# Where VectorE's routing, decision and dot-product work stands among the slabs of a PEER retrieval stage

## What was changed

In the lead, routing of block 0 takes one step a slab over 16 slabs (before: 16 steps over 13 slabs, then the decisions in slabs 13 to 15). Its decisions move to slabs 16 to 19, and the table rows for the gathers to slab 19 (before: 18). The next scores are loaded three weight loads later, and ScalarE's exponential stands behind three more slabs. Dots in the lead begin at k = 5 with one a slab (before: k = 3, two in every fourth). In the tiles the decisions stand behind the slab's rest instead of ahead of it. The gate slabs of tiles 0 to 2 take dots as 1, 1, 1, 2 (before 1, 2, 1, 2), those of tile 3 take 2 or 3 in turn (before 2). Counted out:

| dots | lead | each of tiles 0 to 2 | tile 3 | tail |
|---|---|---|---|---|
| before | 16 | 26 | 34 | 0 |
| after | 11 | 22 | 42 | 9 |

```diff
 # SyncE
                 quad(Q_U + LEAD // 8)
+                for b in range(3):
+                    lin.load(sp, Q_U + LEAD // 8 + 1, b)
                 scores(1)
-                run(sp, Q_U + LEAD // 8 + 1, Q_U + LEAD // 4, quad)
+                lin.load(sp, Q_U + LEAD // 8 + 1, 3)
+                run(sp, Q_U + LEAD // 8 + 2, Q_U + LEAD // 4, quad)
...
 # ScalarE
                 run(act, Q_U, Q_U + LEAD // 8, quad)
-                act.wait_ge(s("softmax_in"), 1)
-                nc.scalar.activation(pick[:, 2, :], pick[:, 2, :], ACT.Exp).then_inc(s("softmax_exp"), 1)
                 for half in (0, 1):
                     act.wait_ge(s("h_turned"), 1)
                     nc.scalar.activation(h_tok[:, half * 512:half * 512 + 512], ps_h[:, half, :], ACT.Copy).then_inc(s("h_tok"), 1)
-                run(act, Q_U + LEAD // 8, QA - 2, quad)
-                quad(QA - 2)
+                for b in range(3):
+                    column(Q_U + LEAD // 8, b)
+                act.wait_ge(s("softmax_in"), 1)
+                nc.scalar.activation(pick[:, 2, :], pick[:, 2, :], ACT.Exp).then_inc(s("softmax_exp"), 1)
+                column(Q_U + LEAD // 8, 3)
+                run(act, Q_U + LEAD // 8 + 1, QA - 1, quad)
                 quad(QA - 1)
...
 # VectorE, tiles
                     for m in range(SEG):
-                        if m == 0:
-                            decide_first(t + 1)
-                        elif m < 3:
-                            decide_side(t + 1, m - 1)
-                            dot(1)
                         lin.dve_before(dve, *at(t, m), inverse=False)
                         if m < PLAIN:
                             lin.dve_after(dve, *at(t, m))
-                            if m == PLAIN - 1:
+                            if m == 0:
+                                decide_first(t + 1)
+                            elif m < 3:
+                                decide_side(t + 1, m - 1)
+                                dot(1)
+                            else:
                                 decide_last(t)
                             continue
...
-                        dot(TILE_DOTS[m % 4] if more else 2)
+                        dot(TILE_DOTS[m % 4] if more else 2 + m % 2)
                         lin.dve_after(dve, *at(t, m))
-                TILE_DOTS = (1, 2, 1, 2)
+                TILE_DOTS = (1, 1, 1, 2)
                 n = 0
-                ROUTED = LEAD // 2 - 3
 # VectorE, lead
                 for m in range(LEAD // 2):
                     lin.dve_slab(dve, Q_U + m // 4, m % 4, inverse=False)
-                    if m < ROUTED:
-                        for r in range(16 * m // ROUTED, 16 * (m + 1) // ROUTED):
-                            n = route(0, r, n)
-                    elif m == ROUTED:
-                        decide_first(0)
-                    else:
-                        decide_side(0, m - ROUTED - 1)
+                    n = route(0, m, n)
                 n = 0
                 for m in range(LEAD // 2, LEAD):
                     k = m - LEAD // 2
                     lin.dve_slab(dve, Q_U + m // 4, m % 4, inverse=False)
-                    if k == 2:
+                    if k == 0:
+                        decide_first(0)
+                    elif k < 3:
+                        decide_side(0, k - 1)
+                    elif k == 3:
                         normalise(0)
                         table_rows()
                     n = route(1, k, n)
-                    if k >= 3:
-                        dot(2 if k % 4 == 1 else 1)
+                    if k >= 5:
+                        dot(1)
```

## The computation

```python
def _peer(h, wq, keys1, keys2, u_tab, v_tab):
    ...
    def block(xb):                                   # 128 tokens
        q = (xb @ wq).reshape(PEER_BLOCK, PEER_HEADS, PEER_DQ)
        q1, q2 = q[..., :PEER_DQ // 2], q[..., PEER_DQ // 2:]
        s1 = jnp.einsum('nhd,hkd->nhk', q1, keys1).astype(jnp.float32)
        s2 = jnp.einsum('nhd,hkd->nhk', q2, keys2).astype(jnp.float32)
        v1, i1 = lax.top_k(s1, PEER_TOPK)            # 16 of 128
        v2, i2 = lax.top_k(s2, PEER_TOPK)
        cand = (v1[..., :, None] + v2[..., None, :]).reshape(PEER_BLOCK, PEER_HEADS, PEER_TOPK * PEER_TOPK)
        vals, ci = lax.top_k(cand, PEER_TOPK)
        e = jnp.take_along_axis(i1, ci // PEER_TOPK, axis=-1) * N_KEYS + jnp.take_along_axis(i2, ci % PEER_TOPK, axis=-1)
        g = jax.nn.softmax(vals, axis=-1).astype(xb.dtype)
        a = jax.nn.gelu(jnp.einsum('nd,nhkd->nhk', xb, u_tab[e]))
        return jnp.einsum('nhk,nhkd->nd', g * a, v_tab[e])
```

## Where the time went without the edit

| what | value |
|---|---|
| median of 3 executions | 2387.51 us (2385.92 to 2395.13) |
| the profiled execution | 2385.92 us, its span 2384.1 us |
| TensorE busy | 2198.1 us (92%) |
| VectorE busy | 1818.4 us (76%) |
| ScalarE busy | 1257.5 us (53%) |
| GpSimd busy | 431.1 us (18%) |
| first and last matmul of the U slabs | 923.9 us, 1681.9 us |

### One profiled run, no edit

How to read it: one execution, slowest core, us unless ns; L and a number is a source line. 1 busy time by engine, 2 the same in 40 slices (tenths; PEclk the granted TensorE clock), 3 DMA queues, 4 the chain that set the end, 5 groups by cost and what they waited for, 6 DMA issues and landing times. The chain is left out here.

```text
span 2384.1 us, 33549 instructions
## 1 busy us (share of the span) xinstructions
PE 2198.1 (92%) x11984; PEld 1193.9 (50%) x11984; DVE 1818.4 (76%) x3809; ACT 1257.5 (53%) x1695; POOL 431.1 (18%) x395
## 2 busy tenths in 40 slices
PE   6799998898788897999999999999999999999997
PEld 3466666443455565444555554544444444444443
DVE  2576543545576664788999999973899999999999
ACT  1466572324566762553444445766655566555653
POOL 0011110000011120022323232430122222222220
PEclk9799999898798898999999999999999999999999
DMA  9565562000565664477899999897778777887771
GB/s 392 230 210 174 188 222 81 18 18 9 205 214 190 237 231 183 161 231 249 270 349 306 349 304 351 308 352 284 294 289 312 287 294 293 310 300 291 295 285 71
DMA packets 192074, 574.29 MB, mean 241 GB/s; under 512 B 18464, under 2 KB 52032, under 8 KB 184256
## 3 DMA queue, kind: packets, MB, share of 16 engines
q1 hardware_dynamic: 113872, 329.69, 40.1%
q0 software_dynamic: 47104, 167.80, 18.9%
q10 hardware_dynamic: 30960, 75.07, 8.1%
HBM read 455.48 MB, written 117.00 MB: 240 GB/s over the span
## 5 line engine op out<-in xcount | busy, mean ns | idle before, releaser
L297 PE MATMUL u_ps<-h_hi,lin_hi 128*128 128x512 f16 x1024 | 390.4, 381 | 8.9 <-PEq L74 8.9
L297 PE MATMUL u_ps<-h_lo,lin_hi 128*128 128x512 f16 x1024 | 390.2, 381 | 0.0
L297 PE MATMUL u_ps<-h_hi,lin_lo 128*128 128x512 f16 x1024 | 390.1, 381 | 0.0
L279 DVE SCALAR_TENSOR_TENSOR lin_lo<-lin_raw,lin_wsc,lin_hi 128x1024 f16<-128x1024 f32 x132 | 169.4, 1284 | 166.5 <-ACT lin_hi L273 165.7
L1886 POOL DMA_INDIRECT row<-v_dram,picked x128 | 179.1, 1400 | 575.5 <-DVE acc L2517 448.5
L1950 POOL DMA_INDIRECT row<-u_rows_dram,picked x128 | 176.0, 1375 | 527.3 <-DVE dot_junk L2131 354.0
L273 ACT ACTIVATE lin_hi<-lin_raw,lin_wsc 128x1024 f16<-128x1024 f32 x132 | 151.1, 1146 | 192.0 <-DVE lin_wsc L138 142.0
L2388 PE MATMUL ps_w<-oh_turned,oh_buf 128*128 128x128 f16 x1024 | 224.3, 219 | 4.4 <-ACT region L2060 4.3
L2628 PE MATMUL y_ps<-region 128*128 128x512 f16 x512 | 194.0, 379 | 1.4 <-PEq L1890 1.4
L2630 PE MATMUL y_ps<-lin_hi,lin_raw 128*128 128x512 f16 x512 | 194.0, 379 | 0.0
L2630 PE MATMUL y_ps<-region 128*128 128x512 f16 x512 | 194.0, 379 | 0.0
(11 more groups left out here) (397 smaller groups left out, 4448.2 us busy)
## 6 DMA issues: line engine op xcount, KB each, us to landing
lin_raw<-w_all_dram SPq DMA_DIRECT2D x132, 512.0 KB
act_scratch<-activated ACTq DMA_DIRECT2D x128, 256.0 KB
wgt_scratch<-region ACTq DMA_DIRECT2D x64, 512.0 KB, 6.3
region<-v_dram SPq DMA_DIRECT2D x15, 2048.0 KB
oh_buf<-v_dram SPq DMA_DIRECT2D x15, 2048.0 KB
proj<-w_mod_dram SPq DMA_DIRECT2D x16, 1536.0 KB, 13.5
act_buf<-w_all_dram SPq DMA_DIRECT2D x38, 512.0 KB, 4.3
lin_hi<-split_scratch SPq DMA_DIRECT2D x64, 256.0 KB
```

Source lines behind the costliest of these rows:

```text
L279: nc.vector.scalar_tensor_tensor(out=self.lo[b][:], in0=self.raw[b][:], scalar=self.wsc[:, self.col(b)], in1=self.hi[b][:], op0=ALU.mult, ...
L297: last = nc.tensor.matmul(self.ps[b % 2][:, half, 0:ts.stop - ts.start], w_[:, kc, :], x_[:, kc, ts], start=(j == 0 and kc == 0), stop=(j ...
```

## Measured

Change in run time: +1.3%.

| | before | after |
|---|---|---|
| median | 2386.72 us (2383.06 to 2395.13, 4 runs) | 2417.09 us (2413.31 to 2426.37, 4 runs) |
| profiled execution | 2385.92 us, span 2384.1 us | 2415.65 us, span 2413.9 us |
| ratio | | 1.0128, 95% interval 1.0088 to 1.0169 |
| busy TensorE, VectorE, ScalarE, GpSimd | 2198.1, 1818.4, 1257.5, 431.1 us | 2214.8, 1817.6, 1256.8, 423.7 us |

The kernel became slower by 1.3%, some 30 us. VectorE's busy time stayed the same: no work was added to it, work was moved.

A forecast was written before the change was run, and what follows sets the result against it. TensorE was taken to bound the lead and tiles 0 to 2, VectorE tile 3, saturated transfers the stretch ahead of the tail. The terms -3 - 2.4 + 9.8 - 2.4 + 1 = +3 us gave 2390.5 us, range 2379 to 2403.

The forecast's parts named there:

- TensorE is full in tiles 0 to 2: Lead and tiles 0 to 2: TensorE sets the pace without idle time, one gate slab in 6.1 us.
- tile 3 is led by VectorE: Tile 3: VectorE has the rests again and leads, at 24.2 of 25 us; a slab takes 6.2 to 6.3 us.
- 8 dots x 1.22 us = 9.8 us: Tile 3: 8 more dots on VectorE, the engine that leads, make it 9.8 us longer.
- 3 us gained from less VectorE work: Lead and tiles 0 to 2: 15 us of VectorE work given up, nearly all off the path, counted as 3 us gained.
- closing a gap of TensorE in the middle of the lead: Mid-lead: decisions moved from slabs 13 to 15 and the later exponential close TensorE's one gap, 2.4 us gained.
- a smaller gap ahead of it: Ahead of the tail: tile 3 moves data at a lower rate, so half of the 4.7 us gap goes, 2.4 us.
- 1 us lost to gathers: Tail: the 9 dots are hidden on VectorE, but their row gathers join the saturated transfers, 1 us lost.
- The strongest way to slower: Tail: 9 gathers, 4.7 MB or 12 us, hold up weight loads while tile 3 pays 9.8 us: 2406 us.

## Review

### Why the prediction was wrong

The forecast was 2390.5 us, 2379 to 2403 us, no change beyond half a per cent; the kernel took 2417.09 us, 1.3% more (ratio 1.0128, interval 1.0088 to 1.0169). The main cause of the slowdown is the move of dot products into the last token tile (tile 3), where VectorE sets the pace: its 16 gate slabs (those in which VectorE also makes one-hots) went from 104.4 to 117.9 us. With the new distribution of dots alone, the kernel took 2406.45 us against 2389.29 us, and those slabs 117.3 us. With the dots of that tile at half width, all gathers kept, they fell back to 105.6 us. The largest miss of the forecast, though, is the lead. Between the 3 us forecast and the 30 us measured lie 27 us: 11.8 us in the lead (5.4 us gained in the forecast, 6.4 us lost), 6.8 us in the tail and the next stage, 4.7 us from the order in the tiles, 3.7 us in the gate slabs of tile 3.

**The tiles.** Right: that TensorE is full in tiles 0 to 2, so that dots taken from there give nearly nothing (from slab 35 to 92, 341.6 us before and 341.7 us after), and that tile 3 is led by VectorE and pays for each added dot. Wrong in size: the term was 8 dots x 1.22 us = 9.8 us, and 13.5 us were measured (12.9 us with the dots alone). What the term left out was a wait: VectorE's busy time grew by 9.0 us (9.7 us with the dots alone), and with up to 3 dots a slab it also waited 4.8 us (4.6 us) for gathered rows, a wait that the kernel before did not have there.

**The lead, the step that failed with the wrong sign.** The forecast had 3 us gained from less VectorE work in the lead and tiles 0 to 2, and another 2.4 us from closing a gap of TensorE in the middle of the lead. (The 17 dots given up were called 15 us of work; at 1.22 us each they are 20.7 us. The 3 us were put down without a working.) Measured: 6.4 us lost. Moving the decision out of slabs 13 to 15 did close that gap, and slab 18 came 2.9 us earlier, but a larger gap opened behind it. Before, slabs 14 and 15 held a `decide_side` (4.4 us) and no route step; after, slabs 17 and 18 hold both, with a rest about 7.9 us of VectorE in each where TensorE needs 5.2 us a slab. I had counted VectorE's work over the stage, which fell, and not slab by slab. The delay reached TensorE through ScalarE: ScalarE waited 7.7 us for a weight scale, the gelu of slab 19 stood behind it in program order, TensorE idled 7.05 us and then ran ten matmuls at 1.2 GHz, some 2 us more. With the new lead alone the kernel took 1.0047 (1.0025 to 1.0068) of the time before. Two route steps moved away from the decision slabs shortened the pause between the gelus of slabs 18 and 19 from 14.1 to 9.8 us and gave back 3.3 of 6.2 us. Of the rest, 0.4 us is TensorE's gap there (2.8 us against 2.4 us before), and the matmuls behind it, at 1.2 GHz for nearly 6 us, cost 2.9 us; the kernel before ran at 2.4 GHz behind its gap, so the rest is mostly the clock. (Another trace with the lead of the kernel before lost 1.7 us to the lower clock behind the same gap of 2.4 us.) The exponential and its two table loads stand in that pause, and in the kernel before between those of slabs 15 and 16; their share is open. The trace shows 1.28 us for a load and 0.40 us of idle time ahead of the first. The Trainium skill, "ScalarE: Activation LUTs", in the section "What ACT_TABLE_LOAD costs", measures 1283 ns for the load and about 1380 ns of drain besides; the load agrees, and no gap as long as that drain stands at either load here.

**The order in the tiles, left out of the sum.** The diff puts the decision behind the slab's rest, and I gave it no term. In tile 3 the rest of slab 96 waits for ScalarE's high part, which waits for TensorE to finish slab 92: VectorE stood 3.1 us with the decision behind it, and TensorE waited 5.6 us for the picks (1.5 before). Slabs 92 to 96 took 29.4 us instead of 24.7, and 29.1 us with this part alone. The time of that kernel, a ratio of 1.0005 (0.9984 to 1.0026), doesn't resolve a few microseconds; the step is shown by the trace only.

**The tail.** Expected: 2.4 us gained from a smaller gap ahead of it and 1 us lost to gathers. Measured: 2.4 us longer, and 3.0 us longer in the stage behind it. The gap did not shrink: TensorE waited 4.7 us in one piece before and 6.9 us in three after, and it waited 4.5 and 7.5 us in two kernels whose tiles are those of before. Two kernels that differ only in the lead differ by as much in both stretches, so no cause is claimed. The strongest way to slower that was named, saturated transfers in the tail holding up the weights for 12 us (2406 us), was not what happened: tail and next stage together lost 5.4 us.

Counted from the gelu of slab 12, the losses of 6.4, 4.7, 13.5, 2.4 and 3.0 us make up, but for rounding, the 29.9 us by which the traces differ.

### What to carry to other kernels

Before moving work between slots of an in-order engine, write each slot's sum next to the pace of the engine that sets the time. A stage with slack on average (VectorE was busy 86 of 100 us in the lead before) still stalls if two neighbouring slots are overfull, and a stage without slack pays for each operation in full, while the stage that gave it up gains nothing if another engine was full there. An operation that waits for another engine, put ahead of one that sets the next stage going, lends its wait to it; look for the boundary where such waits begin.

### What the runs showed of the hardware

The idle time of TensorE cost more than itself: after 7.05 us of idle ten matmuls of 512 columns started 0.43 us apart instead of 0.216. A gap of one length did not always have this price. In the middle of the lead TensorE idled 2.4 us in the kernel before and in the one with only the order in the tiles changed, at the same point of the same program. In the first it went on at 2.4 GHz; in the second seven matmuls started 0.43 us apart, and slabs 12 to 35 took 1.7 us longer. The rows of the first, then of the second:

```profile
1024.59 0.35 PE L239 MATMUL u_tot<-lin_ssq,ones 128*128 128x2 f32 x2 [2.39 <-issue]
1024.80:1028.00 3.20, 3.20 (x17) 1.46 (x17) 1.88 (x15) 2.70 (x3) 0.00 (x0) 1.00 0.57 179
...
1020.35 0.35 PE L239 MATMUL u_tot<-lin_ssq,ones 128*128 128x2 f32 x2 [2.38 <-issue]
1021.20:1024.80 3.60, 3.60 (x10) 1.27 (x9) 1.91 (x12) 3.10 (x4) 0.00 (x0) 0.53 0.67 218
```

In tile 3 of the kernel after the granted clock fell to 0.93 in some stretches of 25 us. Behind a wait of 2.2 us, matmuls of 512 columns with a small one between them started 0.53 us apart, and 0.27 us apart once the clock was back.

The stages ahead of the changed one, with the same program, ended up to 14 us apart in seven traces (first gelu at 930.7 to 945.0 us). In a comparison of two single traces that would have hidden or doubled any one of the parts above, so stretches were counted from a common point inside the changed stage.
